# Two local attentions with the values as the stationary operand and the softmax sums spread and turned once per block

**Trace summary.** The page is one execution under the profiler, slowest core; times in us unless marked ns, Lnnn a source line. Parts: engine busy times, 40 slices in busy tenths (PEclk is TensorE's granted clock), DMA queues, the critical chain, the costliest instruction groups (busy, mean ns, idle before and its releaser), DMA issues.

```text
span 1012.8 us, 12887 instructions
## 1 busy us (share of the span) xinstructions
PE 990.8 (98%) x5280; PEld 801.8 (79%) x5280; DVE 565.3 (56%) x765; ACT 397.4 (39%) x646; POOL 58.3 (6%) x49
## 2 busy tenths in 40 slices
PE   6999999999999999999999999999999999999997
PEld 5877888878888888888888888778878876667786
DVE  3357766657541244334334474476654667889953
ACT  5135563376432342134214354343554620222541
POOL 4000112000000000000000000013000100100300
PEclk9999999999999999999999999999999999999999
DMA  6941102232232322232222223322041555556112
GB/s 200 165 129 44 42 2 84 94 118 105 96 125 88 125 83 83 88 137 108 84 83 83 83 93 120 133 84 83 2 152 43 186 169 149 139 149 185 46 75 83
DMA packets 63363, 104.84 MB, mean 104 GB/s; under 512 B 3975, under 2 KB 27400, under 8 KB 63177
## 3 DMA queue, kind: packets, MB, share of 16 engines
q1 hardware_dynamic: 62968, 103.77, 32.9%
q10 hardware_dynamic: 336, 0.25, 0.1%
HBM read 99.43 MB, written 4.58 MB: 103 GB/s over the span
## 4 chain that ended last, share of the span: by engine, by line
PE 87%; DVE 9%; ACT 2%; issue 2%; DMA 1%; SPq 0%; DVEq 0%; ACTq 0%
PE acc L797 25%; PE acc L798 25%; PE acc L799 24%; PE ps L1089 2%; PE acc L1063 2%; PE psT L1074 2%; PE psT L963 1%; DVE wlr L1843 1%; DVE psT L2229 1%; PE psT L942 1%; DMA raw<-in_w_in_dram 1%; PE ps L963 1%; DVE rt L1870 1%; DVE stat L2244 0%; DVE ysum L2219 0%
## 5 line engine op out<-in xcount | busy, mean ns | idle before, releaser
L797 PE MATMUL acc<-act_hi,wh 128*128 128x512 f32 x464 | 183.8, 396 | 0.3 <-DVE wlr L1843 0.3
L1843 DVE TENSOR_TENSOR wlr<-wl,wh 128x2048 fp32r<-128x2048 f32 (+1 forms) x66 | 145.2, 2203 | 64.8 <-ACT wh L1468 64.8
L799 PE MATMUL acc<-act_hi,wlr 128*128 128x512 f32 x464 | 181.1, 390 | 0.0
L798 PE MATMUL acc<-act_lo,wh 128*128 128x512 f32 x464 | 180.8, 390 | 0.0
L1468 ACT ACTIVATE wh<-wl 128x2048 fp32r<-128x2048 f32 (+1 forms) x68 | 124.2, 1832 | 58.8 <-DMA wl<-in_w_up_dram 35.5
L797 PE MATMUL acc<-wh,act_hi 128*128 128x512 f32 (+1 forms) x352 | 133.2, 378 | 1.0 <-DVE act_lo L1887 0.6
L799 PE MATMUL acc<-wh,act_lo 128*128 128x512 f32 (+1 forms) x352 | 130.5, 371 | 0.0
L798 PE MATMUL acc<-wlr,act_hi 128*128 128x512 f32 (+1 forms) x352 | 130.4, 370 | 0.0
L797 PEld LDWEIGHTS acc<-act_hi,wh 128*128 128x128 f32 x464 | 87.2, 188 | 22.9 <-issue 4.2
L799 PEld LDWEIGHTS acc<-act_hi,wlr 128*128 128x128 f32 x464 | 87.1, 188 | 18.5
L798 PE MATMUL acc<-wlr,hid_hi 128*128 128x512 f32 x256 | 100.9, 394 | 0.0
(11 more groups left out here) (237 smaller groups left out, 1418.0 us busy)
## 6 DMA issues: line engine op xcount, KB each, us to landing
wl<-in_w_up_dram SPq DMA_DIRECT2D x16, 1024.0 KB, 6.5
wl<-in_w_down_dram SPq DMA_DIRECT2D x16, 1024.0 KB, 6.4
wl<-in_c_w_in_dram SPq DMA_DIRECT2D x20, 512.0 KB, 4.9
raw<-in_w_in_dram SPq DMA_DIRECT2D x18, 512.0 KB, 5.0
shifted<-glu_dram SPq DMA_DIRECT2D x32, 262.0 KB, 4.8
wl<-in_a_w_in_dram SPq DMA_DIRECT2D x8, 1024.0 KB, 6.2
wl<-in_w_out_dram SPq DMA_DIRECT2D x4, 1024.0 KB, 6.3
wl<-in_ab_w_out_dram SPq DMA_DIRECT2D x4, 1024.0 KB, 7.5
```

Of the source, the lines that this page charges most:

```text
L797: pe.matmul(dst, hi, x_hi, start=first, stop=False)
L798: pe.matmul(dst, hi, x_lo, start=False, stop=False)
L799: return pe.matmul(dst, lo, x_hi, start=False, stop=last)
L1843: dve.tensor_tensor(wlr[slot][:, kk, cols], wl[slot][:, kk, cols], wh[slot][:, kk, cols].bitcast(F32), ALU.subtract).then_inc(wlo_done, 1)
```

**Starting point.**

- median of 3 runs: 1014.35 us (1013.11 to 1014.64)
- the profiled execution, own time: 1014.59 us
- its span: 1012.8 us, 12887 instructions
- PE, DVE, ACT, POOL busy: 98%, 56%, 39%, 6% of the span
- granted clock of PE: 0.998 over the span
- attention of layer 0, of layer 1: about 63 to 163 us, about 657 to 741 us

**Computes.**

```python
# first block: keys with |i-j| <= 128, relative bias, a sink logit per head
m = jnp.maximum(jnp.max(logits, axis=-1, keepdims=True), sink_l)
p = jnp.exp(logits - m)
denom = jnp.sum(p, axis=-1, keepdims=True) + jnp.exp(sink_l - m)
o = jnp.einsum('bkgncs,bknsd->bkgncd', (p / denom).astype(v.dtype), vb)
# second block: keys 0 <= i-j < 128, ALiBi, a sink; then a gate per channel
out = jnp.einsum('bnkgqs,bnskd->bnqkgd', p.astype(vv.dtype), vv)   # p already divided by its sum
ya = sliding_window_attention(q, k, v, sinks).astype(h.dtype) * jax.nn.silu(ga)
```

**Modification.** In pv the values become the stationary operand (128 keys x 64 channels) and the turned probabilities the moving one (128 queries). The two heads of a pair write partitions 0 to 63 and 64 to 127 of `ps6`, each pair its own 128 columns, so channels are in the partitions already and one bank holds a whole block. The sums are in the wrong layout then: per block DVE takes one reciprocal of 8 sums a row and spreads them over 8 x 64 columns (in layer 1 multiplied with the gate), PE transposes this (the "turn", now ahead of the fourth pv of the block), ACT copies it to `o1` or `o2`, and DVE multiplies `ps6` with it in place. PE's next pv into `ps6` waits for that product. The GLA keys move to `ps7` on PE and ACT alike; in unit 4 the gate step goes ahead of the half tile; at the end of layer 1 the turn precedes the pool matmuls, of which the last two swap places, as do tiles 4 and 5 of the second projection's left operand. The diff, cut to its core:

```diff
@@ attention_unit
-            steps += [("turn", (k - 2) // 4)] if k >= 5 and k % 4 == 1 else []
-            return steps + work + ([("pv", k - 1)] if 1 <= k <= STEPS else [])
+            block_ends = k >= 4 and k % 4 == 0
+            steps += [("spread", k // 4 - 1)] if block_ends else []
+            steps += work
+            steps += [("turn", k // 4 - 1)] if block_ends else []
+            return steps + ([("pv", k - 1)] if 1 <= k <= STEPS else [])
@@ mixer1_steps
-                        work.append((("gla_gate", "gla_decay", "gla_scaled")[(k - 4) % 3], (k - 4) // 3))
+                        gla = (("gla_gate", "gla_decay", "gla_scaled")[(k - 4) % 3], (k - 4) // 3)
+                        work.insert(0 if k == 4 else len(work), gla)
@@ mixer2_steps
-            return steps + [("pool_out", 2), ("pool_out", 3), ("turn", 3), ("pool_out", 0), ("pool_out", 1), ("branches", 0)]
+            return steps + [("pool_out", 2), ("pool_out", 3), ("pool_out", 1), ("pool_out", 0), ("branches", 0)]
@@ ps6_free
-                pvs, keys = 16 * layer + before(layer, at, "pv"), before(layer, at, "gla_keys")
-                if pvs:
-                    pe.wait_ge(oq_done, pvs)
-                if keys:
-                    pe.wait_ge(kst_done, keys)
+                blocks = 4 * layer + before(layer, at, "pv") // 4
+                if blocks:
+                    pe.wait_ge(o_done, blocks)
@@ ps7_free
                 turns = 4 * layer + before(layer, at, "turn")
-                gates = before(layer, at, "gla_gate")
+                gates, keys = before(layer, at, "gla_gate"), before(layer, at, "gla_keys")
                 pe.wait_ge(vtok_done, layer + 1)
                 if turns:
-                    pe.wait_ge(o_done, turns)
+                    pe.wait_ge(sT_out, turns)
                 if gates:
                     pe.wait_ge(gx_done, gates)
+                if keys:
+                    pe.wait_ge(kst_done, keys)
@@ PE, pv
-                    ps6_free(layer, at)
-                    if k == 0:
-                        pe.wait_ge(relf_sb, 1)
-                    for j in range(2):
-                        for b, kb in enumerate(kbs):
-                            last = pe.matmul(ps6[:, 64 * j:64 * j + 64],
+                    if hp == 0:
+                        ps6_free(layer, at)
+                    for b, kb in enumerate(kbs):
+                        for j in range(2):
+                            last = pe.matmul(ps6[64 * j:64 * j + 64, hp * P:(hp + 1) * P],
+                                             VTOK[layer][:, kb, 64 * g:64 * g + 64],
                                              PT[layer][:, (2 * b + j) * P:(2 * b + j + 1) * P],
-                                             VTOK[layer][:, kb, 64 * g:64 * g + 64],
                                              start=b == 0, stop=b == len(kbs) - 1)
@@ PE, turn
-                    if layer == 0:
-                        pe.wait_ge(oq_done, 4 * (i + 1))
-                    else:
-                        pe.wait_ge(gated_oq, i + 1)
+                    pe.wait_ge(spread_done, 4 * layer + i + 1)
                     ps7_free(layer, at)
                     for hp in range(4):
-                        last = pe.transpose(ps7[:, hp * P:(hp + 1) * P], OQ[layer][:, hp, :], ident[:, :])
-                    last.then_inc(oT_done, 1)
+                        last = pe.transpose(ps7[:, hp * P:(hp + 1) * P], SPREAD[layer][:, hp, :], ident[:, :])
+                    last.then_inc(sT_done, 1)
@@ ACT, softmax
-                                       accum_out=SM[layer][:, i % 2, j, 2:3]).then_inc(exp_done, 1)
+                                       accum_out=SUMS[layer][:, (i // 4) % 2, 2 * (i % 4) + j:2 * (i % 4) + j + 1])\
+                           .then_inc(exp_done, 1)
@@ ACT, turn
-                    act.wait_ge(oT_done, 4 * layer + i + 1)
+                    act.wait_ge(sT_done, 4 * layer + i + 1)
                     act.activation(OO[layer][:, o0:o0 + 4, i * P:(i + 1) * P],
-                                   ps7[:, :].rearrange("p (h n) -> p h n", h=4), ACT.Copy).then_inc(o_done, 1)
+                                   ps7[:, :].rearrange("p (h n) -> p h n", h=4), ACT.Copy).then_inc(sT_out, 1)
@@ DVE
-                elif what == "pv":
-                    dve.wait_ge(exp_done, 2 * (k + 1))
-                    chain.link(dve.reciprocal(sm[:, :, 3:4], sm[:, :, 2:3]))
-                    dve.wait_ge(pv_done, k + 1)
-                    dve.tensor_tensor(OQ[layer][:, i % 4, :].rearrange("p (j d) -> p j d", j=2),
-                                      ps6[:, 0:P].rearrange("p (j d) -> p j d", j=2),
-                                      sm[:, :, 3:4].to_broadcast([P, 2, 64]), ALU.mult).then_inc(oq_done, 1)
-                    if layer == 1 and i % 4 == 3:
...
-                        dve.tensor_tensor(oq2[:, :, :], oq2[:, :, :],
-                                          ga2[:, i // 4, :].rearrange("p (h n) -> p h n", h=4), ALU.mult)\
-                           .then_inc(gated_oq, 1)
+                elif what == "spread":
+                    dve.wait_ge(exp_done, 8 * (block + 1))
+                    chain.link(dve.reciprocal(rsum[:, :], sums))
+                    if block:
+                        dve.wait_ge(sT_done, block)
+                    if layer == 0:
+                        dve.tensor_copy(spread, rsum_cols).then_inc(spread_done, 1)
+                    else:
+                        dve.wait_ge(evA_done, evacs_before(TILE_AT[N_GA, i], "A") + 1)
+                        dve.tensor_tensor(spread, ga2[:, i, :].rearrange("p (h d) -> p h d", d=64), rsum_cols, ALU.mult)\
+                           .then_inc(spread_done, 1)
+                elif what == "pv" and i % 4 == 3:
+                    dve.wait_ge(pv_done, k + 1)
+                    dve.wait_ge(sT_out, 4 * layer + n + 1)
+                    dve.tensor_tensor(result, ps6[:, :].rearrange("p (h n) -> p h n", h=4), result, ALU.mult)\
+                       .then_inc(o_done, 1)
```

More of the change, by code:

```diff
@@ L271, in block_kernel @@
         pT1 = sA("pT1", [P, 3 * 2 * P])
-        sm1 = sA("sm1", [P, 2, 2, 4])
-        oq1 = sA("oq1", [P, 4, P])
+        sm1 = sA("sm1", [P, 2, 2, 2])
+        spread1 = sA("spread1", [P, 4, P])
+        sums1 = sA("sums1", [P, 2, 8])
+        rsum1 = sA("rsum1", [P, 8])
         sink1 = sA("sink1", [P, 8])
@@ L308, in block_kernel @@
         pT2 = eA("pT2", [P, 2 * 2 * P])
-        sm2 = eA("sm2", [P, 2, 2, 4])
-        oq2 = eA("oq2", [P, 4, P])
+        sm2 = eA("sm2", [P, 2, 2, 2])
+        spread2 = eA("spread2", [P, 4, P])
+        sums2 = eA("sums2", [P, 2, 8])
+        rsum2 = eA("rsum2", [P, 8])
         sink2 = eA("sink2", [P, 8])
@@ L414, in block_kernel @@
         pv_done = sem("pv_done")
-        oq_done = sem("oq_done")
-        oT_done = sem("oT_done")
+        spread_done = sem("spread_done")
+        sT_done = sem("sT_done")
+        sT_out = sem("sT_out")
         o_done = sem("o_done")
@@ L451, in block_kernel @@
         gain_step = sem("gain_step")
-        gated_oq = sem("gated_oq")
         hhi_done = sem("hhi_done")
@@ L1013, in ps6_free, with ps7_free @@
             def ps6_free(layer, at):
-                pvs, keys = 16 * layer + before(layer, at, "pv"), before(layer, at, "gla_keys")
-                if pvs:
-                    pe.wait_ge(oq_done, pvs)
+                blocks = 4 * layer + before(layer, at, "pv") // 4
+                if blocks:
+                    pe.wait_ge(o_done, blocks)
+            def ps7_free(layer, at):
+                turns = 4 * layer + before(layer, at, "turn")
+                gates, keys = before(layer, at, "gla_gate"), before(layer, at, "gla_keys")
+                pe.wait_ge(vtok_done, layer + 1)
+                if turns:
+                    pe.wait_ge(sT_out, turns)
+                if gates:
+                    pe.wait_ge(gx_done, gates)
                 if keys:
                     pe.wait_ge(kst_done, keys)
-            def ps7_free(layer, at):
-                turns = 4 * layer + before(layer, at, "turn")
-                gates = before(layer, at, "gla_gate")
-                pe.wait_ge(vtok_done, layer + 1)
-                if turns:
-                    pe.wait_ge(o_done, turns)
-                if gates:
-                    pe.wait_ge(gx_done, gates)
             def mixer_step_pe(layer, step, at):
@@ L1113, in mixer_step_pe @@
                     pe.wait_ge(ks_done, i + 1)
-                    ps6_free(layer, at)
+                    ps7_free(layer, at)
                     for b in range(NBLK):
-                        last = pe.transpose(ps6[:, b * P:(b + 1) * P], bb[:, b * P:(b + 1) * P], ident[:, :])
+                        last = pe.transpose(ps7[:, b * P:(b + 1) * P], bb[:, b * P:(b + 1) * P], ident[:, :])
                     last.then_inc(kT_done, 1)
@@ L1183, in mixer_step_pe @@
                     elif i == 0:
-                        pe.wait_ge(oq_done, 2 * STEPS)
```

(26 more changed lines are left out.)

11 lines of the change are left out of this document (3 added, 8 removed).

**Predicted.** TensorE (PE), busy 98% of the span, was taken as the bound. Gains of 2.4 us in layer 0 and 4.5 in layer 1 sum to 6.9, from a median of 1014.35 to 1007.5 us; range 1003 to 1012.

**Outcome.** Faster: a run takes 0.53% less time than it did.

The changed kernel takes 1009.09 us (median of 5 runs, 1008.81 to 1009.43) against 1014.64 us before (5 runs, 1013.11 to 1015.81): a ratio of 0.9947, interval 0.9936 to 0.9959. That is 5.55 us faster where 6.9 was forecast. The profiled span went from 1012.8 to 1007.6 us.

What follows compares the result with a forecast made beforehand.

Steps and rivals of the forecast that it cites:

- The pv matmuls: pv steps of both layers: 0.057 us an instruction plus 0.2 a step for getting in and out; 9.3 us off PE.
- The bound of 0.053: Lower bound for one pv instruction, 0.057 us being taken; the upper bound was 0.115, as before the change.
- the worst case: Full drain of one 0.27 us matmul at both ends of a pv step: 0.54 us a step, losing 1.6 us of PE.
- Units 4 to 7: Layer 0, units being step-list rounds: DVE's product waits for ACT's turn copy; pv's 2.3 us gain gone, 0.3 more lost.
- the late end of the bounds: Transposes at unit 6's softmax come at 102.1, or at 101.4 if the small DVE instruction takes 0.17.
- Units 8 and 9: Layer 0: same wait behind ACT's decay exponentials, unit 9's softmax at 117.1; no gain up to here, including the earlier 0.3.
- Units 10 to the end of layer 0: Three pv steps of 12 and four of 8 give 2.5 us, less 0.1 for block 2's turn awaiting its spread: 2.4.
- Layer 1: Second attention stage: 3.2 us from pv, 0.9 from the first turn's wait, 0.4 at the end; 4.5 us gained.
- A: Slower, pv halves run one after another: 1034 us, or about 1018.5 if only the streams don't overlap; chance 0.09.
- B: DVE's wait for ACT's copy loses another 2 to 3 us in units 4 to 13; about 1010.5 us, chance 0.22.
- C: No wait arises: 9.3 us and the idle times go, giving 1003.4 us; chance 0.13.
- D: Nothing measurable: B with a drain of 0.4 us a step, 1013.5 us; chance 0.07.

Runs made afterwards that it cites:

- The early copy: Changed kernel with, on ACT alone in layer 0, unit 4's gate moved behind block 0's turn copy and unit 8's decay behind block 1's: 1006.53 us.
- the turn behind pv: On top of ACT's earlier turn copies, PE takes the pv step of unit 11 ahead of the turn of block 2: 1005.09 us.
- the kernel with one half: Changed kernel with pv loops exchanged and both heads of a pair writing the same column half, one after the other: 1018.38 us.
- the kernel with the heads apart: Changed kernel with the two pv loops exchanged, all matmuls of one column half issued before those of the other: 1009.63 us.
- the kernel with the spread first: Changed kernel with, on DVE alone in layer 0, the spread of blocks 0 to 2 moved ahead of the next softmax: 1009.52 us.

**Why the prediction was right, and where its size was off.**

The direction, the mechanism and the range were right: 1009.09 lies in 1003 to 1012. The size was 1.4 us too good. By the lengths of the stages, units 4 to 9 gave 0.55 less than forecast and the rest of layer 0 1.09 less, while layer 1 gave 0.53 more, so the total is nearer than its parts.

**The pv matmuls.** 0.88, 0.66 and 0.43 us were priced for steps of 12, 8 and 4. Measured, with 0.09 for getting in: 0.81 + 0.09 = 0.90, 0.59 + 0.09 = 0.68, and 0.37 + 0.09 = 0.46. An instruction takes 0.0545 where 0.057 was taken, and getting in and out 0.24 where 0.2 was. The bound of 0.053 was the right end, and the tiled matmuls of the earlier trace rows the right row. The prediction has about the same price for a load of 64 columns and for a stream shared by two halves; which of them sets 0.0545 no run separates.
The page "TensorEngine Tiling (Array Packing)" of the Trainium skill, section "Key Properties", says that a change of tiling mode drains TensorE. The runs put 0.24 us a step on getting in and out, where such a drain would lie, and not the 0.54 of the worst case.

**Units 4 to 7.** The chain came as forecast, on the clock of before: product 89.36 (forecast 89.6, right after the copy), softmax of unit 5 89.97 (90.3), of unit 6 97.48 (97.85), the transposes of the earlier trace rows 102.11 (101.4 to 102.1). The small DVE instruction that could have taken 0.17 took 1.19 this time, so the late end of the bounds held; it started beside a POOL instruction and ended 0.03 behind it, as it had in the kernel before (last section). Logits of unit 8 came 0.68 late where 0.3 was taken. The gain that was eaten is 2.5 by the prediction's own prices (four steps of 8, three of 12), not the 2.3 that it names, and PE's work in this piece did fall by 2.47. PE's idle time of about 2 us, expected ahead of the transposes of unit 6, appeared as 0.40, 2.06 and 1.10 at three steps around them. The early copy shows the cause: 2.5 us for two moved items. The spread took 0.43 here, not 0.69.

**Units 8 and 9.** No loss up to the transposes of unit 10 was forecast; 0.55 was measured (58.46 us after the stage's start against 57.91). The copy of the turn, which the earlier trace rows had placed at 116.4, ended later on the clock of before, as the product's row of the changed kernel, DVE's timeline, shows:

```profile
117.83 0.69 DVE L1994 TENSOR_TENSOR o<-ps,o 128x512 f32<-128x512 f32 x1 [1.56 <-ACT o L1568]
```

117.83 is 117.16 on that clock, and the product was forecast from 116.4 to 117.1: 0.76 late, of which 0.68 is the late arrival from units 4 to 7. So no new step failed here; the first one was 0.4 short and was carried on, which is most of the 0.55.

**Units 10 to the end of layer 0.** This is the step that failed: 2.4 forecast, 1.31 measured (44.80 to 43.49). PE's work there fell by 2.9, more than the 2.5 of the forecast, but its idle time grew by 1.6. The term that was mis-sized is the turn of block 2 waiting for its spread: 0.1 in the prediction, 1.43 in the trace. The wait ahead of unit 16's transposes, which grew from 0.91 to 1.41, wasn't in the sum at all. DVE's timeline of the changed kernel around the turn:

```profile
137.21 0.52 DVE L1971 TENSOR_SCALAR sm<-sm 128x2 f32<-128x2 f32 x1
137.64 0.19 DVE L1979 RECIPROCAL rsum<-sums 128x8 f32<-128x8 f32 x1
137.87 1.35 DVE L1983 COPY spread<-rsum 128x512 f32<-128x512 f32 x1
```

with POOL's timeline beside it:

```profile
137.66 1.27 POOL L1353 TENSOR_TENSOR sq_sum<-ka,sq 128x512 f32<-128x512 f32 x1
```

The spread took 1.35 where the one of block 0, with POOL idle, took 0.43. That is 0.9 of the 1.43; the rest, by the order of these rows, is that DVE reaches it behind a softmax. The wait itself is settled by the turn behind pv, which bought 0.80 of it back with work for PE.

**Layer 1.** 4.5 forecast, 5.03 measured. The first turn and the output projection wait for nothing, as said. PE's timeline of the changed kernel, the rows that answer to the earlier trace rows:

```profile
678.70 0.60 PE L1106 MATMUL ps<-ident_ones,spread 128*128 128x128 f32 x4
...
738.18 0.80 PE L805 MATMUL acc<-wh,act_hi 128*128 128x512 f32 x1
```

0.87 and 0.41 of idle time are gone; PE's work fell by 3.75, half a microsecond more than the 3.2 of the sum.

**The rivals.** A, the halves one after the other, is refuted by the pitch of 0.109 for a pair. The kernel with one half shows what A would have been: 1018.38, where the milder of its two prices said 1018.5 (with 0.115 an instruction, where 0.109 was measured, so the agreement is in part luck).
The rule of the Trainium skill that stood beside A ("TensorE: Matmul & The Clock Gate", "Part 3: Packing small matmuls — row/col tiling") has weight loads overlap only between different row groups; here, with one row group throughout, the trace of the kernel with one half has loads that start 0.002 us after the matmul before them and the next matmul 0.107 after that, so they overlap with a running matmul of the same rows, and the measurement decides.
B, the waits eat layer 0, is half true: they ate 5.8 of 6.5 us there, but through the spread more than through units 8 and 9. C, no wait arises (1003.4), is wrong for this change, yet it is nearly where the kernel gets once four items are moved: 1004.34. That is luck: 3.0 us of waits are left there, and PE has lost 10.2 us of work where C counts 9.3. D is refuted by the interval. Time didn't move outside the stages: 0.76 and 5.03 less the 0.67 by which the first stage began later is 5.1 of the span's 5.2.

**What to carry to other kernels.**

Two heads in two column halves halved the price of short matmuls, but a saving on the bounding engine is only kept where its suppliers had slack: in layer 1 all of it, in layer 0 a ninth. When an instruction gets a new producer on another engine, look where that producer's in-order list has it, and what is queued behind the waiting instruction; moving two items of other work behind the new one was worth nearly half as much again as the change (2.5 us). Moving the spread forward on DVE only moved the wait, because the next thing in the chain, ACT's copy, still stood behind a rounding.

**What the runs showed of the hardware that was not expected.**

Matmuls of the other column half start beside running ones although matmuls of the same half are queued between them: with four and four instructions a step lasts 0.59 as with the halves in turn, with six and six 1.08 against 0.81. In strict order eight would have lasted 0.91 to 1.02: seven or eight times 0.109 and 0.15 for getting out. The single starts in the trace of the kernel with the heads apart show it directly, since starts closer than 0.109 can only be of different halves. In the step of 8 shown, the second start comes 0.013 after the first, so it passes three instructions of the first half; in the step of 12 the other half sets in 0.275 after the first start, when three of the first half have started and three have not, so it again passes three. Whether three is the limit was not tried.

DVE's 128x512 copy between two buffers took 0.43 alone and 1.35 while POOL ran a 128x512 instruction with two operands; in the changed kernel it ended 0.29 after POOL's did (139.22 against 138.93), which looks as if it had stood still until then. The small instruction behind the softmax (128x2, 0.17 elsewhere) says the same more sharply: it was long six times in the kernels before and after the change, and each time it started while POOL ran and ended 0.02 to 0.03 after POOL's instruction, as at 99.36 against 99.33 in the kernel before (0.82) and at 101.39 against 101.36 in the changed one (1.19). With the spread moved out of POOL's way it took 0.43 in block 2 too, on DVE's timeline of the kernel with the spread first:

```profile
135.57 0.43 DVE L1983 COPY spread<-rsum 128x512 f32<-128x512 f32 x1
...
137.43 1.18 DVE L1971 TENSOR_SCALAR sm<-sm 128x2 f32<-128x2 f32 x1
```

There the small instruction behind the softmax pays instead, 1.18 for 0.17. That puts back the exponentials on ACT, the rounding behind them and so the copy for which the product waits, and is part of why the moved spread brought nothing.
